# Computing the z gate early, running two state scans in one loop, and issuing the K/Q projection one job ahead

**Profile.** One profiled execution on the slowest core, in us unless ns is written; L12 is line 12 of the kernel. 1 busy time (PEld: TensorE's weight loads), 2 busy tenths in 40 slices (PEclk: granted clock), 3 DMA queues, 4 the chain that ended last, 5 costly groups with the idle time before them and its releaser, 6 DMA issues.

```text
span 2648.9 us, 38463 instructions; the slowest of 8 cores (2626.4 to 2648.9 us)
## 1 busy us (share of the span) xinstructions
PE 1906.8 (72%) x12218; PEld 982.4 (37%) x12324; DVE 1085.5 (41%) x1919; ACT 1203.9 (45%) x2260; POOL 371.3 (14%) x330
## 2 busy tenths in 40 slices
PE   6743722663545435777999999999976489979998
PEld 2332311331222212333555555555533244434443
DVE  0125455446656553544132332322237545424442
ACT  0013514442343321223988888889922344314431
POOL 0000000001434341222000000000000023232212
PEclk9955955785777767989998998989958699989999
DMA  8524116200000004110000000000035199546632
GB/s 247 157 69 130 17 40 171 36 9 0 0 1 0 1 20 87 40 40 21 2 2 2 2 2 1 2 2 2 2 65 190 43 117 111 80 111 62 66 49 96
DMA packets 161915, 138.82 MB, mean 52 GB/s; under 512 B 111020, under 2 KB 141868, under 8 KB 160696
## 3 DMA queue, kind: packets, MB, share of 16 engines
q0 software_dynamic: 124352, 64.01, 16.4%
q1 hardware_dynamic: 24888, 59.77, 7.6%
q10 hardware_dynamic: 12480, 12.58, 1.6%
HBM read 150.01 MB, written 25.17 MB: 66 GB/s over the span
## 4 chain that ended last, share of the span: by engine, by line
PE 62%; DVE 15%; ACT 10%; issue 7%; DMA 4%; POOL 1%; DVEq 1%; SPq 0%; ACTq 0%; another core or an unknown queue 0%; POOLq 0%
PE pb L163 60%; PE pb L166 2%; DVE xn L147 2%; ACT L144 2%; DVE osum L160 1%; ACT sqj L144 1%; DVE xw L147 1%; ACT kraw L144 1%; DMA xt<-x 1%; DMA woutb<-w_out 1%; DVE ltmp L155 1%; DVE Hb L147 1%; DVE Hf L147 1%; ACT cv L144 1%; ACT fraw L144 1%
## 5 line engine op out<-in xcount | busy, mean ns | idle before, releaser
L144 ACT ACTIVATE PT<-pb 128x512 bf16<-128x512 f32 (+1 forms) x1280 | 595.8, 532 | 88.1 <-PE pb L163 71.6
L163 PE MATMUL pb<-vA,PT 128*128 128x129 bf16 x4352 | 377.5, 227 | 3.1 <-ACT PT L144 0.5
L163 PE MATMUL pb<-qT,kT 64*128 64x512 bf16 (+1 forms) x1280 | 347.8, 362 | 9.2 <-ACT PT L144 5.5
L163 PEld LDWEIGHTS pb<-vA,PT 128*128 128x128 bf16 x4352 | 254.6, 99 | 144.5 <-issue 130.2
L163 PE MATMUL pb<-h2T,wgb 128*128 128x512 bf16 (+1 forms) x1214 | 179.7, 291 | 43.7 <-DMA wgb<-w_ffn_in 24.9
L166 PE MATMUL pb<-cmb,xn 128*128 128x128 bf16 x408 | 51.6, 306 | 186.3 <-DVE xn L147 170.7
L155 DVE SCALAR_TENSOR_TENSOR facc<-fraw,pc,facc 128x1024 f32<-128x1024 f32 x88 | 113.0, 1285 | 134.4 <-ACT facc L144 129.1
L163 PEld LDWEIGHTS pb<-qT,kT 64*128 64x128 bf16 x1280 | 110.4, 94 | 144.6 <-issue 73.0
L163 PE MATMUL pb<-h2T,wub 128*128 128x512 bf16 x683 | 156.9, 379 | 1.6 <-issue 0.3
L163 PE MATMUL pb<-wfob,actT 128*128 128x512 bf16 x690 | 151.6, 379 | 0.7
L163 PEld LDWEIGHTS pb<-h2T,wgb 128*128 128x128 bf16 x1232 | 90.9, 98 | 143.3 <-issue 57.6
(11 more groups left out here) (190 smaller groups left out, 2745.5 us busy)
## 6 DMA issues: line engine op xcount, KB each, us to landing
xt<-x SPq DMA_DIRECT2D x51, 512.0 KB, 4.6
wab<-w_ada SPq DMA_DIRECT2D x12, 1024.0 KB, 5.8
wab<-w_ada ACTq DMA_DIRECT2D x12, 1024.0 KB, 6.5
wgb<-w_ffn_in POOLq DMA_DIRECT2D x44, 256.0 KB, 5.3
wub<-w_ffn_in POOLq DMA_DIRECT2D x44, 256.0 KB, 5.5
hTs<-hT POOLq DMA_DIRECT2D x8, 1024.0 KB, 5.0
hTg<-hTs SPq DMA_DIRECT2D x8, 1024.0 KB, 4.8
x1s<-x1t POOLq DMA_DIRECT2D x16, 512.0 KB, 5.1
```

The costliest lines, as they stand in the source:

```text
L144: return k.op("act", lambda e: e.activation(out=out, in_=in_, func=func, **kw), reads, writes)
L163: return k.op("pe", lambda e: e.matmul(out, lhsT=lhsT, rhs=rhs, start=start, stop=stop), reads, writes, inc=inc)
```

**Old kernel.**

| what | value |
|---|---|
| time, median of 2 runs | 2646.64 us (2645.67 to 2647.6) |
| time of the profiled execution | 2650.39 us |
| its span on the slowest core | 2648.9 us (cores: 2626.4 to 2648.9) |
| PE busy | 1906.8 us, 72% |
| ACT busy | 1203.9 us, 45% |
| DVE busy | 1085.5 us, 41% |
| ACT_TABLE_LOAD | x46, 59.0 us, 1283 ns each |
| other half's state-space stage | starts at about 177 us |
| own norm and transpose | about 386 to 475 us |
| own convolution | about 475 to 598 us |
| backward scan | about 598 to 641.5 us |
| chunk loop | about 641.5 to 978 us |
| K/Q/V projection | about 1008 to 1260 us |

**Computes.**

```python
proj = h @ w_in[l]
q, k, v, z, xbc, dt_raw = jnp.split(proj, IN_SPLITS, axis=-1)
q = partial_rope(q...); k = partial_rope(k...)
...
# ssd_chunked, one direction: 128-token chunks
y_diag = einsum(cb, decay_in, x)
states = einsum(bq, decay_st, x)
def step(h, inp):                       # carried from chunk to chunk
    st, dcy = inp
    return dcy[..., None, None] * h + st, h
y_off = einsum(cq, prev, exp(a_cs))     # prev: state before each chunk
...
y = y_f + y_b + skip
gated = y * silu(z)                     # the z gate
out = rmsnorm(gated, norm_w)
```

**Change tried.** It does three things. The z products and their SiLU move from the chunk loop to the norm and transpose part: after the second half of a group, the z tiles of the group before are computed into `sza` (17 tiles kept in bf16), through PSUM banks 4 and 5. The forward scan moves out of the chunk loop into the loop of the backward scan, one update of each direction in a step, with buffers and a PSUM bank of its own, and its states are kept in `Hfa`. In the K/Q projection the eight matmuls and the copy of the next job are issued ahead of the rotation of the present one. To make room, hT and wz are placed at the top of SBUF and released before the scans.

```diff
         def hT_s2(ids, st_):
             ln_stage2(st_, lambda i, kc, ids=ids: (hT[:, :, ids[i] * 128:(ids[i] + 1) * 128], bhT[ids[i]]))
             g0 = ids[0]
-            if bg and g0 >= 8:
-                bg.pop(0)()
+            if own:
+                while zq:
+                    z_tile(zq.pop(0))
+                zq.extend(ci for ci in ids if ci < 17)
...
+        def z_tile(ci):
+            bk = 4 + (ci % 2)
+            for kc in range(8):
+                mm(pb[bk][:, :], hT[:, kc, ci * 128:(ci + 1) * 128], wz[:, kc, :], kc == 0, kc == 7, [bhT[ci], bwz], [bpb[bk]], kc == 7)
+            act(sza[:, ci, :], pb[bk][:, :], AF.Silu, [bpb[bk]], [bsza[ci]])
         st_next = hT_s1(groups[0])
         for gi, ids in enumerate(groups):
             st_cur = st_next
             if gi + 1 < len(groups):
                 st_next = hT_s1(groups[gi + 1])
             hT_s2(ids, st_cur)
+        while zq:
+            z_tile(zq.pop(0))
...
         def state_update(ci, d, H, bH):
             si = 1 if d == 0 else 4
             ti = 2 if d == 0 else 5
-            tt("dve", dw[:], dta[:, d, ci, :], EC[:, si, ci, :], ALU.mult, [bdta, bEC], [bdw])
-            tt("dve", x3(xw[:]), x3(x_tok[:, ci, :]), bc3(dw[:], 8, 64), ALU.mult, [bxtok[ci], bdw], [bxw])
+            xw_, bxw_, dw_, bdw_, bk = (xw, bxw, dw, bdw, 7) if d == 1 else (xw2, bxw2, dw2, bdw2, 6)
+            tt("dve", dw_[:], dta[:, d, ci, :], EC[:, si, ci, :], ALU.mult, [bdta, bEC], [bdw_])
+            tt("dve", x3(xw_[:]), x3(x_tok[:, ci, :]), bc3(dw_[:], 8, 64), ALU.mult, [bxtok[ci], bdw_], [bxw_])
             for g in range(2):
...
             tt("dve", x3(H[:]), x3(H[:]), bc3(EC[:, ti, ci, :], 8, 64), ALU.mult, [bH, bEC], [bH])
-            tt("dve", H[:], H[:], pb[7][:, :], ALU.add, [bH, bpb[7]], [bH])
+            tt("dve", H[:], H[:], pb[bk][:, :], ALU.add, [bH, bpb[bk]], [bH])
...
-            for ci in range(16, -1, -1):
-                cp("act", Hbb[:, ci, :], Hb[:], [bHb], [bHbb[ci]])
-                if ci >= 1:
-                    state_update(ci, 1, Hb, bHb)
             k.op("dve", lambda e: e.memset(Hf[:], 0.0), [], [bHf])
+            for step in range(17):
+                cb_ = 16 - step
+                cp("act", Hbb[:, cb_, :], Hb[:], [bHb], [bHbb[cb_]])
+                if cb_ >= 1:
+                    state_update(cb_, 1, Hb, bHb)
+                cp("act", Hfa[:, step, :], Hf[:], [bHf], [bHfa[step]])
+                if step < 16:
+                    state_update(step, 0, Hf, bHf)
...
             def stage_b(ci):
-                cp("act", Hfb[:], Hf[:], [bHf], [bHfb])
...
-                for kc in range(8):
-                    mm(pb[6][:, :], hT[:, kc, cs], wz[:, kc, :], kc == 0, kc == 7, [bhT[ci], bwz], [bpb[6]], kc == 7)
...
             def stage_b2(ci):
-                act(sz[:], pb[6][:, :], AF.Silu, [bpb[6]], [bsz])
-                tt("dve", y1[:], y1[:], sz[:], ALU.mult, [by1, bsz], [by1])
+                tt("dve", y1[:], y1[:], sza[:, ci, :], ALU.mult, [by1, bsza[ci]], [by1])
...
-                if ci < 16:
-                    state_update(ci, 0, Hf, bHf)
...
+        jprev = kq_mm(jobs[0])
+        for ji, job in enumerate(jobs):
+            jcur = jprev
+            if ji + 1 < len(jobs):
+                jprev = kq_mm(jobs[ji + 1])
+            kq_post(job, jcur)
```

More of the change, by code:

```diff
@@ L355, in ssd_phase @@
         mS = k.mark()
-        hT = k.sb("hT", [128, 8, n], BF16); bhT = [Buf(f"hT{i}") for i in range(ntile)]
+        topS = k.sb_end
+        hT = k.sb_top("hT", [128, 8, n], BF16); bhT = [Buf(f"hT{i}") for i in range(ntile)]
         x_tok = k.sb("x_tok", [128, ntile, 512], BF16); bxtok = [Buf(f"xtok{i}") for i in range(ntile)]
@@ L361, in ssd_phase @@
             bBT = [Buf("BT0"), Buf("BT1")]; bCT = [Buf("CT0"), Buf("CT1")]
-            wz = k.sb("wz", [128, 8, 512], BF16); bwz = Buf("wz")
-            Hbb = k.sb("Hbb", [128, 17, 512], BF16); bHbb = [Buf(f"Hbb{i}") for i in range(17)]
+            wz = k.sb_top("wz", [128, 8, 512], BF16); bwz = Buf("wz")
+            sza = k.sb("sza", [128, 17, 512], BF16); bsza = [Buf(f"sza{i}") for i in range(17)]
         dta = k.sb("dta", [128, 2, ntile, 8], F32); bdta = Buf("dta")
@@ L387, in hT_s2 @@
                 k.dma("pool", ld, hTs_d[gq].rearrange("p (c t) -> p c t", t=512), hT[:, :, g0 * 128:(g0 + 4) * 128], reads=[bhT[i] for i in ids])
+        zq = []
+        def z_tile(ci):
[3 more added lines that the diff above has]
+            act(sza[:, ci, :], pb[bk][:, :], AF.Silu, [bpb[bk]], [bsza[ci]])
         st_next = hT_s1(groups[0])
@@ L478, in ssd_phase @@
         k.barrier()
+        k.sb_end = topS
+        if own:
+            Hbb = k.sb("Hbb", [128, 17, 512], BF16); bHbb = [Buf(f"Hbb{i}") for i in range(17)]
+            Hfa = k.sb("Hfa", [128, 17, 512], BF16); bHfa = [Buf(f"Hfa{i}") for i in range(17)]
         Yf = k.sb("Yf", [128, 8, 128], F32); Yb = k.sb("Yb", [128, 8, 128], F32); bYf = Buf("Yf"); bYb = Buf("Yb")
@@ L499, in x3 @@
             return ap.rearrange("p (h q) -> p h q", q=64)
+        xw2 = k.sb("xw2", [128, 512], BF16); bxw2 = Buf("xw2")
+        dw2 = k.sb("dw2", [128, 8], F32); bdw2 = Buf("dw2")
         def state_update(ci, d, H, bH):
@@ L503, in state_update @@
             ti = 2 if d == 0 else 5
-            tt("dve", dw[:], dta[:, d, ci, :], EC[:, si, ci, :], ALU.mult, [bdta, bEC], [bdw])
-            tt("dve", x3(xw[:]), x3(x_tok[:, ci, :]), bc3(dw[:], 8, 64), ALU.mult, [bxtok[ci], bdw], [bxw])
+            xw_, bxw_, dw_, bdw_, bk = (xw, bxw, dw, bdw, 7) if d == 1 else (xw2, bxw2, dw2, bdw2, 6)
+            tt("dve", dw_[:], dta[:, d, ci, :], EC[:, si, ci, :], ALU.mult, [bdta, bEC], [bdw_])
+            tt("dve", x3(xw_[:]), x3(x_tok[:, ci, :]), bc3(dw_[:], 8, 64), ALU.mult, [bxtok[ci], bdw_], [bxw_])
             for g in range(2):
-                mm(pb[7][:, g * 256:(g + 1) * 256], B_tok[:, ci, g * 128:(g + 1) * 128], xw[:, g * 256:(g + 1) * 256], True, True,
-                   [bBtok[ci], bxw], [bpb[7]], g == 1)
+                mm(pb[bk][:, g * 256:(g + 1) * 256], B_tok[:, ci, g * 128:(g + 1) * 128], xw_[:, g * 256:(g + 1) * 256], True, True,
+                   [bBtok[ci], bxw_], [bpb[bk]], g == 1)
             tt("dve", x3(H[:]), x3(H[:]), bc3(EC[:, ti, ci, :], 8, 64), ALU.mult, [bH, bEC], [bH])
-            tt("dve", H[:], H[:], pb[7][:, :], ALU.add, [bH, bpb[7]], [bH])
+            tt("dve", H[:], H[:], pb[bk][:, :], ALU.add, [bH, bpb[bk]], [bH])
         if not own:
@@ L560, in stage_b @@
                 for g in range(2):
-                    mm(pb[4][:, g * 256:(g + 1) * 256], CT[:, g, cs], Hfb[:, g * 256:(g + 1) * 256], True, True, [bCT[g], bHfb], [bpb[4]], g == 1)
+                    mm(pb[4][:, g * 256:(g + 1) * 256], CT[:, g, cs], Hfa[:, ci, g * 256:(g + 1) * 256], True, True, [bCT[g], bHfa[ci]], [bpb[4]], g == 1)
                 for g in range(2):
                     mm(pb[5][:, g * 256:(g + 1) * 256], CT[:, g, cs], Hbb[:, ci, g * 256:(g + 1) * 256], True, True, [bCT[g], bHbb[ci]], [bpb[5]], g == 1)
-                for kc in range(8):
-                    mm(pb[6][:, :], hT[:, kc, cs], wz[:, kc, :], kc == 0, kc == 7, [bhT[ci], bwz], [bpb[6]], kc == 7)
             def stage_b2(ci):
@@ L659, in build @@
             k.barrier(); return nc, k
+        jobs = []
         for (wt, bw, dstT, bdl, ncol) in ((wk, bwk, kT, bkT, 512), (wq, bwq, qT, bqT, 512 if g < 4 else (128 if g == 4 else 0))):
             if ncol == 0: continue
-            dcols = slice(g * 512, g * 512 + ncol)
[L663 to L682, removed]
@@ new lines, in build, with kq_mm, kq_post @@
+            for c in range(4):
+                jobs.append((wt, bw, dstT, bdl, ncol, c))
+        def kq_mm(job):
+            wt, bw, dstT, bdl, ncol, c = job
+            j = rc[0] % 2; rc[0] += 1
+            for kc in range(8):
+                mm(pb[j][:, 0:ncol], wt[:, kc, c * 128:(c + 1) * 128], hTg[:, kc, 0:ncol], kc == 0, kc == 7, [bw, bhTg], [bpb[j]], kc == 7)
+            cp("act", kraw[j][:, 0:ncol], pb[j][:, 0:ncol], [bpb[j]], [bkraw[j]])
+            return j
+        def kq_post(job, j):
+            wt, bw, dstT, bdl, ncol, c = job
+            dcols = slice(g * 512, g * 512 + ncol)
+            mm(pb[2 + j][:, 0:ncol], Rmb, kraw[j][:, 0:ncol], True, True, [bcmb, bkraw[j]], [bpb[2 + j]], True)
+            tt("dve", rt1[:, 0:ncol], pb[j][:, 0:ncol], cosg[:, 0:ncol], ALU.mult, [bpb[j], bcs], [brt1])
+            tt("dve", rt2[:, 0:ncol], pb[2 + j][:, 0:ncol], sing[:, 0:ncol], ALU.mult, [bpb[2 + j], bcs], [brt2])
+            tt("pool", dstT[:, c, dcols], rt1[:, 0:ncol], rt2[:, 0:ncol], ALU.add, [brt1, brt2], [bdl[c][g]])
```

**Outcome.** New time over old: 0.9861, so faster.

The changed kernel takes 2612.56 us (median), against 2648.93 us for the kernel before on the same chip: ratio 0.9861, 95% interval 0.9846 to 0.9875, about 36 us less. Ratios use only executions in which no die ran at a lower granted clock than the other; of the run with doubled rotary products one such execution is left, so its time has no interval, but in its five others the cores of the undisturbed die took 2563 to 2580 us, against 2591 to 2611 us for the changed kernel's cores.

What follows compares the result with a forecast made beforehand. The prediction held every touched stage bound by latency along in-order queues, VectorE's setting the chunk loop's period, not by a full engine. Loop -98, scan +38, z +38 and K/Q -40 sum to -62 us: 2585 us, range 2548 to 2614.

Steps and rivals of the forecast that it cites:

- the scan would take one whole update after the other on VectorE: Scan loop: VectorE, busy 37.39 of 43.50 us with 16 updates, takes 16 more in series, adding about 38 us.
- the z matmuls are not free beside an idle TensorE: Norm part: next group's squares stand behind the z SiLUs on ScalarE, so each burst is in series, adding 38 us.
- As expected the clock rose within a stretch: z bursts: the clock rises within each burst, so the matmuls take 38 us, not 53.
- The 0.39 us a matmul: z matmuls: price read from the chunk loop, giving 53 us for 136 matmuls at the 1.2 GHz level.
- three waits: Chunk loop, VectorE: 1.69 us for z's SiLU, 1.28 for a table load, 2.95 for the update; 17 chunks, 98 us less.
- K/Q would lose most of TensorE's 60.4 us wait for the bf16 copy: K/Q projection: all but the last job of each of eight groups can lose the wait, about 40 us less net.
- rotary work: K/Q projection: rotary work takes back some of the removed copy wait, leaving about 40 us less.
- The sum, -62 us: Whole kernel: loop -98, scan +38, z +38, K/Q -40, giving -62 us and 2585 us.
- the z term: Norm part: 136 z matmuls moved there in bursts, in series, adding 38 us.
- faster by over 2% (0.62): Whole kernel: the case given chance 0.62, against 0.34 for within 2% and 0.04 for slower by over 2%.
- The path by which the kernel would have become slower: GpSimd or TensorE paces the loop: update gains 50, z costs 53, scan 38, projection gains nothing; about 2688 us.
- Its gain from the update alone, put at 50 us: Chunk loop in the slower case: only the 2.95 us update is gained, 50 us.

**Why the prediction was right in direction and too high in size.**

Main cause of the measured outcome: most of what the chunk loop gained was paid back in the stages that took its work over, and the gain that stayed is mostly the K/Q projection's. On core 0 the loop fell by 75.2 us, the norm part grew by 30.0 and the scan by 37.9, and K/Q fell by 26.7. With the K/Q part alone the kernel took 2626.81 us, 22 us less than before; with K/Q and the early z gate 2622.56, a step whose intervals overlap; with everything 2612.56.

- That the scan would take one whole update after the other on VectorE, for 38 us: right. It measured 37.9 us, and with the forward update put back into the loop the scan fell from 82.0 to 43.7 us and the loop rose from 260.0 to 303.6. Interleaving the two directions gave no overlap, because the pace is one engine's queue (VectorE busy 69.94 of 82.00 us) and not a chain of waits between engines.
- That the z matmuls are not free beside an idle TensorE, for 38 us: right in mechanism, 8 us too high in size. They ran in three stretches of 8.7, 8.9 and 18.4 us, 36 us in all, so their own time was nearly right. As expected the clock rose within a stretch: in the first the granted clock was 0.57 of full speed for the first 2.97 us and 1.00 for the rest. Behind the first two stretches the squares of a later group wait on ScalarE behind the z SiLUs, and VectorE waits for the squares: 15.72 and 13.47 us of idle time instead of 7.24 and 4.75, so these are in series. Behind the third no squares are left, and part of it ran beside the last group's normalisation. From its first squares to the first convolution matmul the part grew from 86.4 to 116.4 us, so 30.0 of the 36 us counted. The kernel with the K/Q part alone and the one with K/Q and the early gate show the same growth (86.2 to 116.1). The 0.39 us a matmul from which the prediction started was read from one chunk of the loop (seven in 2.70 us; in the chunk before, seven took 1.68) and is no price of the lower level: there the first matmuls of a stretch followed each other every 0.43 us, which is 58 us for 136 and not 53.
- That the chunk loop loses three waits, 5.9 us a chunk and 98 us in all: the three are gone, and the term was too high by 23 us. It measured 75.2. First, the wait for the SiLU was read from one chunk (1.69 us); its mean over the 16 chunks that waited in the kernel before is 21.9 / 16 = 1.37 us. Second, the update was worth 2.7 us and not 2.95. Third, the gate multiply, no longer late, now runs while GpSimd computes `Yb` (a decay product of a later chunk, from SBUF to SBUF), and takes 1.50 us in 14 of 17 chunks, where before it took 0.69 in eleven: 23.1 us in all instead of 13.4. 16 x (1.37 + 1.28 + 2.7) less these 9.7 us is 76 us. With `Yb` held back the multiply took 0.69 us again in every chunk, but a chunk fell only from 14.19 to about 14.0 us, because `Yb` then delayed a later operation of VectorE. The Trainium skill's page "SBUF — State Buffer", section "Who interferes with whom", has a VectorE instruction with two SBUF inputs contend with a GpSimd instruction that reads SBUF, and one with at most one such input not, unless it runs in a 2-port mode; the trace agrees for the multiply with two SBUF operands (1.50 us) and the one with a PSUM operand (0.69 us).
- That K/Q would lose most of TensorE's 60.4 us wait for the bf16 copy, 40 us net: this is the step that failed in kind. The wait did fall, to 20.8 us, but a new one took its place. Of the 51 us that all but the last job of each group could lose (60.4 x 44 / 52), the prediction took 11 off for "rotary work" and named no wait. With jobs closer together, the single pair of product tiles binds VectorE to GpSimd's add, 64.4 us of VectorE's idle time after against 9.0 before, and TensorE in turn waits 22.9 us for VectorE's read of its PSUM bank, against 0.4 before. TensorE's idle time in the stage fell only from 62.6 to 48.1 us; the other 12 us came from its busy time, 180.70 to 168.48, as the granted clock went from 0.88 to 0.94. With two pairs of product tiles the stage took 180.2 us instead of 216.6, and the kernel 2582.98.
- The sum, -62 us, was 26 us too large: it took every size at its likely value and missed the loop by 23 us and K/Q by 13; that the z term was 8 us too dear made up for part, which is luck. The measured 2612.56 us lies 1.4 us inside the slow end of the range (2614), and the case held most likely, faster by over 2% (0.62), did not come. The path by which the kernel would have become slower (GpSimd or TensorE pacing the loop) did not come either: a chunk fell from about 18.7 to 13.9 us between the first and the last gate multiply. Its gain from the update alone, put at 50 us, counts 17 chunks; the update runs in 16, which is 47.

**What to carry to other kernels.**

Moving work from one stage to another gains only the difference between its price here and there: price it in the new stage's binding queue, and an idle engine there is no gift if the engine that collects its results is in the chain. When a software pipeline brings jobs closer together, ask which single buffer is read last: here a single pair of product tiles held back 36 of the 63 us that the pipelined stage could give. Where one wait goes, look at what the freed instruction will now run beside.

**What was not expected of the hardware.**

- A GpSimd operation of 1.90 us on SBUF stretched a VectorE multiply of 0.69 us with two SBUF operands to 1.50 us; held back, it stretched an operation on 128x2 elements from 0.17 to 0.79 us, which then ended with it; each held in 14 of 17 chunks. A multiply with one PSUM operand kept its 0.69 us.
- Closing gaps in front of TensorE raised its granted clock in the same stage with the same work: 0.88, 0.94 and 0.99 of full speed (2.4 GHz being the upper of its two levels) with 62.6, 48.1 and 23.3 us of idle time, so each microsecond of idle time removed gave back some more in shorter matmuls.
- A removed table load gave 1.29 us on the chain (2.15 us from the scaled statistics to the normalisation before, 0.86 after). The Trainium skill's page "ScalarE: Activation LUTs", section "What ACT_TABLE_LOAD costs", has 1283 ns for the load, which agrees, and a drain of about 1380 ns beside it, which this chain doesn't show.
